# Splitting a projection stage of a hybrid encoder layer and interleaving its parts with attention

### What does this kernel compute?

```python
h = rms_norm(x, g_mix)
u = h @ w_in + b_in                       # columns: GLU value | GLU gate | q | k | v
y_conv = silu(layer_norm(depthwise_conv31(a * sigmoid(gate))))
y_attn = windowed_gqa_with_sink(rope(q), rope(k), v)      # |i-j| <= 128, 8 heads, 2 kv heads
x = x + concat(y_conv, y_attn) @ w_out + b_out
x = x + memory_cross_attention(rms_norm(x), rms_norm(mem))  # 4 heads, 256 memory rows
x = x + (silu(h3 @ w_gate) * (h3 @ w_up)) @ w_down          # h3 = rms_norm(x), d_ff 2816
out = rms_norm(x, g_final)
```

### What was edited?

A1 is split in two. Part 0 has the norm statistics of the group's four x tiles and the scaled, transposed first two; part 1 the q, k and v projections, the other two tiles and the rotations. Part 0 of group i+2 is issued right after the mixer of i, ahead of memory attention's norm statistics. A2 is split by its two weight units: the first half goes in between the last head of memory attention and its output projection, the second half stays ahead of the FFN. In the prologue the four weight units of A1 and A2 are no longer cast by the software queue: they are loaded as float32 into SBUF, cast on VectorE and stored to the scratch buffer. The software queue starts with the memory projections' weights, and these projections move behind A1 and A2 of group 1.

```diff
-    conv_order = ["q", "kv", "glu0", "glu1", "kvm0", "kvm1", "kvm2", "kvm3", "out0", "out1",
+    conv_order = ["kvm0", "kvm1", "kvm2", "kvm3", "out0", "out1",
...
-    def stage_A1(i):
+    a1_state = {}
+
+    def stage_A1(i, part=2):
...
+        if part in (0, 2):
+            for t in range(2):
+                norm_sq(xld[t][:], xld_b[t], st, sb_, t)
+            norm_rstd(st, sb_, 0, 2)
+            for t in range(2):
+                norm_apply(xld[t][:], xld_b[t], st, sb_, t, 0, h_i, t)
+            a1_xload(i, 2)
+            a1_xload(i, 3)
+            for t in range(2, 4):
+                norm_sq(xld[t % 2][:], xld_b[t % 2], st, sb_, t)
+            norm_rstd(st, sb_, 2, 2)
+            a1_state[i] = (st, sb_, wq_ap, wq_b, wkv_ap, wkv_b)
+        if part == 0:
+            return
         qkv(0)
         qkv(1)
...
-    def stage_A2(i):
+    def stage_A2(i, part=2):
...
-        for u in range(2):
+        for u in ((0, 1) if part == 2 else (part,)):
...
+        if part == 0:
+            return
...
-    def memattn(i, ctx):
+    def memattn(i, ctx, filler=None):
...
             m_pv(hm)
+        if filler is not None:
+            filler()
         wl = [wload("wo%d" % u) for u in range(2)]
...
+    def emit_fast_units():
+        stg = [arena[:, k * 8192:(k + 1) * 8192].bitcast(F32) for k in range(2)]
+        stg_b = [Buf(atoms[16 * k:16 * k + 16]) for k in range(2)]
+        ubf = arena[:, 16384:16384 + UNIT]
+        ubf_b = Buf(atoms[32:40])
+        fsem = [DmaSem(nc, "fast_ld%d" % k) for k in range(2)]
+        ssem = DmaSem(nc, "fast_st")
+        plan = [("q", [(1024, 1536, 0)], 512), ("kv", [(1536, 1792, 0)], 256),
+                ("glu0", [(0, 256, 0), (512, 768, 256)], 512), ("glu1", [(256, 512, 0), (768, 1024, 256)], 512)]
+        for k, (n, parts, w) in enumerate(plan):
+            sl = k % 2
+            s3 = stg[sl][:, 0:KC * w].rearrange("p (kc n) -> p kc n", kc=KC)
+            for (c0, c1, d0) in parts:
+                sc.op("sp", lambda s3=s3, c0=c0, c1=c1, d0=d0: nc.sync.dma_start(out=s3[:, :, d0:d0 + (c1 - c0)], in_=kcview(w_in_d, c0, c1)),
+                      writes=[stg_b[sl]], dma=fsem[sl])
+            sc.op("dve", lambda sl=sl, w=w: nc.vector.tensor_copy(ubf[:, 0:KC * w], stg[sl][:, 0:KC * w]),
+                  reads=[stg_b[sl]], writes=[ubf_b])
+            sc.op("sp", lambda n=n, w=w: nc.sync.dma_start(out=scr[uidx[n]][:, 0:KC * w], in_=ubf[:, 0:KC * w]),
+                  reads=[ubf_b], writes=[], dma=ssem)
...
     emit_consts()
-    ensure_conv(3)
+    emit_fast_units()
+    ensure_conv(5)
...
     stage_A1(0)
     stage_A2(0)
     emit_diag_units()
-    mem_prologue()
     if NG > 1:
         stage_A1_pre(1)
         stage_A1(1)
         stage_A2(1)
+    mem_prologue()
     for i in range(NG):
         if i + 2 < NG:
             stage_A1_pre(i + 2)
         mixer(i)
+        if i + 2 < NG:
+            stage_A1(i + 2, 0)
         ctx = memattn_pre(i)
         if i + 2 < NG:
-            stage_A1(i + 2)
-        memattn(i, ctx)
+            stage_A1(i + 2, 1)
+        memattn(i, ctx, filler=(lambda i=i: stage_A2(i + 2, 0)) if i + 2 < NG else None)
         ctx = ffn_pre(i)
         if i + 2 < NG:
-            stage_A2(i + 2)
+            stage_A2(i + 2, 1)
         ffn(i, ctx)
```

More of the change, by code:

```diff
@@ L568, in stage_A1 @@
         rs = i % 2
-        st, sb_ = next_stat()
-        wq_ap, wq_b = wload("q")
+        if part in (0, 2):
+            st, sb_ = next_stat()
+            wq_ap, wq_b = wload("q")
+            wkv_ap, wkv_b = wload("kv")
+        else:
+            st, sb_, wq_ap, wq_b, wkv_ap, wkv_b = a1_state[i]
         wq3 = wq_ap[:, 0:KC * 512].rearrange("p (kc n) -> p kc n", kc=KC)
-        wkv_ap, wkv_b = wload("kv")
         wkv3 = wkv_ap[:, 0:KC * 256].rearrange("p (kc n) -> p kc n", kc=KC)
@@ L1005, in build_program @@
     dens_b = bufs(2)
+    def emit_fast_units():
[17 more added lines that the diff above has]
+                  reads=[ubf_b], writes=[], dma=ssem)
+            me = ("d", ssem, ssem.count)
+            for a in scr_buf[n].atoms:
+                a.w = me
+            for a in ubf_b.atoms:
+                a.r.append(me)
     def emit_diag_units():
```

### What does the profiler show before the change?

The page is one execution under the profiler, slowest core; times in us unless marked ns, Lnnn a source line. Parts: engine busy times, 40 slices in busy tenths (PEclk is TensorE's granted clock), DMA queues, the critical chain, the costliest instruction groups (busy, mean ns, idle before and its releaser), DMA issues.

```text
span 2869.6 us, 30651 instructions; the slowest of 8 cores (2846.7 to 2869.6 us)
## 1 busy us (share of the span) xinstructions
PE 2147.6 (75%) x11005; PEld 1044.3 (36%) x11192; DVE 1000.5 (35%) x1521; ACT 773.8 (27%) x1212; POOL 75.6 (3%) x93
## 2 busy tenths in 40 slices
PE   2337568776679966997679956898679967896787
PEld 1223333333334433443334433344334433443343
DVE  1502353212443145323444234432443234323432
ACT  1122532104321242204331153213322142214221
POOL 1000011000000000000000000000000000000000
PEclk9668778898789977998799977899789988997899
DMA  9797097993214611344223612245123431343132
GB/s 142 124 208 191 14 161 138 158 204 97 87 75 155 213 44 60 118 167 143 74 88 131 193 46 103 89 154 185 45 70 137 152 116 59 132 153 103 59 135 107
DMA packets 102838, 346.58 MB, mean 121 GB/s; under 512 B 15226, under 2 KB 54394, under 8 KB 76578
## 3 DMA queue, kind: packets, MB, share of 16 engines
q1 hardware_dynamic: 55298, 296.27, 30.9%
q0 software_dynamic: 42784, 31.56, 10.5%
q10 hardware_dynamic: 4608, 16.78, 1.8%
HBM read 355.31 MB, written 52.30 MB: 142 GB/s over the span
## 4 chain that ended last, share of the span: by engine, by line
PE 60%; DVE 15%; ACT 7%; issue 7%; DMA 6%; another core or an unknown queue 3%; SPq 1%; DVEq 0%; POOL 0%; ACTq 0%; POOLq 0%
PE bank L543 48%; PE bank L981 10%; DVE arena L915 4%; DMA xld<-x 3%; DVE hT L519 2%; DMA ropec<-rope_cc 2%; ACT xnb L506 1%; ACT junk L494 1%; DMA wslot<-wscratch 1%; ACT arena L758 1%; DVE arena L921 1%; PE bank L514 1%; PE bank L810 1%; DVE qrot L595 1%
## 5 line engine op out<-in xcount | busy, mean ns | idle before, releaser
L543 PE MATMUL bank<-hT,wslot 128*128 128x512 bf16 (+1 forms) x3814 | 872.4, 390 | 58.8 <-DVE hT L519 33.7
L543 PEld LDWEIGHTS bank<-hT,wslot 128*128 128x128 bf16 x3904 | 390.6, 100 | 535.4 <-issue 108.6
L543 PE MATMUL bank<-wslot,arena 128*128 128x512 bf16 x1008 | 262.9, 415 | 85.8 <-DVE arena L921 69.2
L981 PE MATMUL bank<-wslot,arena 128*128 128x512 bf16 x1384 | 309.3, 383 | 14.4 <-DMA wslot<-wscratch 13.1
L494 ACT ACTIVATE junk<-xres 128x1024 bf16<-128x1024 f32 x96 | 101.4, 1057 | 679.1 <-DVE xres L988 339.4
L960 ACT ACTIVATE arena<-bank 128x512 f32<-128x512 f32 x176 | 105.1, 597 | 558.4 <-PE bank L543 558.4
L514 PE MATMUL bank<-ident,xnb 128*128 128x128 bf16 x784 | 86.8, 280 | 213.2 <-ACT xnb L506 211.7
L962 DVE SCALAR_TENSOR_TENSOR arena<-arena,bank 128x512 f32<-128x512 f32 x176 | 121.0, 687 | 352.7 <-ACT arena L960 352.7
L543 PE MATMUL bank<-gl,wslot 128*128 128x512 bf16 x969 | 216.3, 381 | 7.2 <-DMA wslot<-wscratch 3.2
L981 PEld LDWEIGHTS bank<-wslot,arena 128*128 128x128 bf16 x1408 | 138.6, 99 | 184.0 <-issue 21.5
L543 PEld LDWEIGHTS bank<-wslot,arena 128*128 128x128 bf16 x1024 | 106.9, 105 | 216.5 <-issue 116.4
(11 more groups left out here) (111 smaller groups left out, 1600.0 us busy)
## 6 DMA issues: line engine op xcount, KB each, us to landing
wslot<-wscratch SPq DMA_DIRECT2D x204, 1024.0 KB, 5.0
wslot<-wscratch SPq DMA_DIRECT2D x32, 992.0 KB, 5.4
xld<-x SPq DMA_DIRECT2D x32, 512.0 KB, 5.9
xres<-x SPq DMA_DIRECT2D x32, 512.0 KB, 9.3
out<-xres ACTq DMA_DIRECT2D x32, 512.0 KB, 7.3
wslot<-wscratch SPq DMA_DIRECT2D x16, 512.0 KB, 5.6
wscratch<-w_gate POOLq DMA_DIRECT2D x11, 512.0 KB, 35.7
wscratch<-w_up POOLq DMA_DIRECT2D x11, 512.0 KB, 42.3
```

What stands on the lines that cost most here:

```text
L543: ins = nc.tensor.matmul(out_ap, l, r, start=(k == 0 and start_first), stop=(k == n - 1))
L981: return nc.tensor.matmul(bk[:], actT[:, c, t * P:(t + 1) * P], w3[:, cl, u * 512:(u + 1) * 512], start=(c == 0), stop=(c == NFC - 1))
```

### How long did it take before?

| what | value |
|---|---|
| time, median of 2 runs | 2864.29 us (2860.01 to 2868.58) |
| profiled execution, its own time | 2870.77 us |
| span of its slowest core | 2869.6 us |
| PE (TensorE) busy | 2147.6 us, 75% |
| DVE (VectorE), ACT (ScalarE), POOL (GpSimd) busy | 35%, 27%, 3% |
| mean granted TensorE clock, core 4 | 0.866 |
| chain that ended last | PE 60%, DVE 15%, ACT 7%, issue 7%, DMA 6% |

### What was predicted before the run?

TensorE, busy 75% of the span, was taken to bound the kernel wherever fed. About 60 us from 6 of 8 groups plus a net 5 us from the prologue gave a forecast of 2800 us, range 2758 to 2838.

### Did it help?

New time over old: 1.0055, so slower.

The changed kernel is slightly slower: the ratio to the kernel before is 1.0055, 95% interval 1.0036 to 1.0074, some 16 us. The medians over all runs, 2887.6 us against 2870.61 us, are not used for it: in part of the executions of either kernel one die runs at a lower clock, and the ratio leaves these out.

What follows compares the result with a forecast made beforehand.

Steps and rivals of the forecast that it cites:

- the six interleaved groups: Waits in 6 of 8 groups: 11 us each, less a few us where the first FFN waits for converted weights: 60 us.
- the prologue: Before the first group: x about 45 us later, 64 us back less 25 us, shorter x loads; net 5 us gained, uncertain by 30.
- Half of A2 ahead of memory attention's output projection: TensorE's 8.97 us wait after memory attention's last head: about 6.9 us of independent work fills it, gaining 7 to 8 us.
- the wait ahead of the FFN: TensorE ahead of the FFN: A2's other half outlasts the FFN norm's short chain, so the 2.54 us wait stays.
- A1 split, 3 us a group: TensorE's 7.24 us wait ahead of A1: squares come first, but only rotary, bound by VectorE, starts some 3 us earlier.
- The prologue's serial path, priced as volume: Before the first x tile: six casts (57 us) and 11 MB of direct loads and stores (33 us); about 45 us later.
- What comes back in the prologue: Between the diagonals' end and the squares: 64 us returned, less 25 us for the memory projections, and shorter x loads.
- The rival that was named: Prologue: serial load, cast and store, starved, puts first projection 120 us back, about 2875 us; no chance of its own given.
- The later place of the memory projections: End of the prologue: the memory projections, now last, take 25 us off the 64 us that come back.

### Why was the prediction wrong?

The prediction added up 60 us from the six interleaved groups and 5 us from the prologue, and forecast 2800 us. Measured, the groups gave 34 us and the prologue cost 49.

The main cause: the prologue. The four weight units that A1 (q, k and v) and A2 (the GLU half) need were taken from the software DMA queue and sent through SBUF, loaded, cast and stored one after another on the queue that also loads x, while that software queue cast six other units. The first squares of x came at 128.6 us instead of 54, the first group's convolution at 302.4 us instead of 253.6 (mean of the cores). With the old prologue and the same interleaved groups the kernel took 2828.8 us where before took 2862.0.

- **Half of A2 ahead of memory attention's output projection: right, in size too.** The forecast was 7 to 8 us a group, with the wait ahead of the FFN unchanged. The 8.97 us hole became 0.20 us, the FFN's wait stayed at 2.54 us, and with A2 alone split, on the old prologue, the groups took 46.5 us less, 7.8 us for each of six. A part that the sum did not name: the projection behind the hole also ran faster, 13.97 us at a granted clock of 1.00 where it had been 15.49 us at 0.90.

- **A1 split, 3 us a group: wrong.** The prediction said that rotary, bound by VectorE, would start 3 us earlier. It starts as late as before: 15.8 us after the end of the mixer's output projection in the group read before (1387.68 to 1403.51), 16.1 us after (2063.41 to 2079.54). In both kernels rotary stands on VectorE right behind a small step (0.17 us) that waits for ScalarE's squares. Before, that step was the one of A1's second pair of x tiles, at 1403.34. After, the x tiles' step ran at 2074.41, but the step of memory attention's four squares now comes behind it and waited until 2079.37, since ScalarE squared those x tiles first and then the four residual tiles. VectorE kept to its program order: rotary started at 2079.54, though the product it reads had been finished at 2071.5. The prediction saw these four squares ahead of the scaling of x on ScalarE and overlooked their follower on VectorE. Measured, A1 whole was 10 us faster over the six groups than A1 split.

- **The prologue's serial path, priced as volume: too cheap, the first half of the term that decided.** The prediction took six casts at 9.5 us a MB (57 us) and 11 MB of direct loads and stores at 3.0 us a MB (33 us), 90 us in all, to stand ahead of x, which would come 45 us later; it was 74 us. The casts were priced about right: over the first 130 us they held the DMA engines for 42.8% of the time, some 56 us, and with them held back behind A1 of group 0 the first squares came 49 us sooner, at 79.6 us, and the kernel ran 51 us faster. What failed is the 33 us: the direct path alone, without casts beside it, took 57 us, with the DMA engines 0.62 busy, because each unit's load, cast and store waited for one another. Busy time per MB gives elapsed time only while the engines are kept busy. With the casts beside it, the path took 106 us (10.89 to 116.86) where 90 had been priced, and another 12 us went by for the rotary table and x.

- **What comes back in the prologue: too large, the other half.** The prediction gave back the whole 64 us between the convolution's diagonal weights (made on VectorE) and the squares of group 1's x, charged 25 us for the late memory projections, and its sum leaves about 11 us for shorter x loads: 50 us. But x of group 1 still has to be loaded behind the diagonals, 19 us, so 44 came back; A1 and A2 of groups 0 and 1 ran 15 us shorter (why was not tested), and the memory projections took 29 us, 14 of them a wait for the convolution's weights. Sum 30 us instead of 50. Together with the 29 us above, that is the step from 5 us gained to 45 lost on the slowest cores (49 in the mean). The later place of the memory projections was right in sign: with all casts on the software queue and only that place changed, the first convolution starts at 230.2 us, 23 us ahead of before.

- **The rival that was named did happen in kind.** "The serial load, cast and store of the four units, starved by the software queue" was to put the first projection 120 us back, for 2875 us. The measured time, some 16 us above before, is close to that partly by luck: the loss at the start was 74 us and not 120, and the groups gave 34 us and not 60. The range, 2758 to 2838 us, left this outcome out.

Of the 49 us, the means of the cores give shares: late memory projections 23 won, the serial direct path 23 lost (253.1 us with the casts held back against 230.2 with the units on the software queue), the casts beside it 49 lost (302.4 against 253.1).

The Trainium skill, "DMA: Bandwidth & Descriptors", section "Queues, rings and completion order", says that each DMA engine serves the queues that have work in turn, a packet at a time. The trace agrees with a shared set of engines: a load of 2 MB on the hardware queue took 38.4 us beside the software queue's casts and 11.7 us without them. How the turns are cut no run here shows.

### What carries over to other kernels?

Price a chain of transfers at the head of a kernel step by step, with what else is in flight, and not by its volume: here 33 us of volume took 57 us alone and 106 us beside the casts. Issue what nobody needs yet behind what the first stage waits for; here that alone was worth 51 us. Follow an interleaving on every engine that works in order: a piece that moved forward on TensorE and ScalarE gained nothing here, since a small step of VectorE ahead of its follower waited for the work it had overtaken. A change that does two things is best timed as two, since here a gain of 34 us and a loss of 49 us left some 16 us that look like nothing.

### What did the runs show of the hardware?

While the software queue's casts run, the 16 DMA engines are full at a low counted rate. Windows of the changed kernel's prologue, while the casts ran beside the direct loads and after (stretch and length, busy us and instructions of PE, PEld, DVE, ACT, POOL, then granted TensorE clock, DMA share, GB/s; a packet counts whole where it starts, so a share can pass 1):

```profile
10.90:49.30 38.40, 5.25 (x24) 5.19 (x24) 0.84 (x4) 1.49 (x2) 0.00 (x0) 1.00 1.04 156
...
77.30:117.00 39.70, 0.00 (x0) 0.00 (x0) 6.31 (x4) 0.00 (x0) 0.00 (x0) 1.00 0.56 152
```

With a busy share of 1.04 they moved 156 GB/s, and with 0.56 nearly the same 152. From 202 to 221 us, loading x, rotary tables and weights that lie ready in bfloat16, they moved 298 GB/s at 0.84. So the busy share did not tell the rate. Part of that is the count: a cast unit is counted with the 1 MB of bfloat16 that it writes, though it reads 2 MB of float32; the sizes of the single pieces differ too, and what share each has was not tested. And a load of 4 KB, the attention sinks', took 18.3 us to land beside the casts, 6.7 us without them, behind the same loads of its own queue.
